# RWKV-7 chunk scan: N·A and the KX·V product made in the inversion, two hops a chunk, and the inner inverse in Horner form

**Profiler page.** One profiled execution on the slowest core, in us unless ns is written; L12 is line 12 of the kernel. 1 busy time (PEld: TensorE's weight loads), 2 busy tenths in 40 slices (PEclk: granted clock), 3 DMA queues, 4 the chain that ended last, 5 costly groups with the idle time before them and its releaser, 6 DMA issues. The chain is left out here.

```text
span 4217.2 us, 85220 instructions
## 1 busy us (share of the span) xinstructions
PE 3944.5 (94%) x36213; PEld 3629.2 (86%) x36213; DVE 2359.7 (56%) x4632; ACT 1541.6 (37%) x2869; POOL 154.7 (4%) x152
## 2 busy tenths in 40 slices
PE   8999999999989999889978999969989899999998
PEld 4889999999988888889977777769869889999997
DVE  4445656332278886348877777545632464444446
ACT  3113232231177554334326666534411441111112
POOL 0000000000001111010000000000011000000000
PEclk9999999999999999999989999989998999999999
DMA  5323223233355554555641111042323031111112
GB/s 209 83 90 93 90 89 98 80 97 113 114 148 144 147 163 134 168 152 176 215 159 35 42 34 35 21 169 98 103 80 114 27 110 46 48 43 49 42 31 83
DMA packets 375321, 418.74 MB, mean 99 GB/s; under 512 B 50250, under 2 KB 317052, under 8 KB 374076
## 3 DMA queue, kind: packets, MB, share of 16 engines
q1 hardware_dynamic: 362703, 368.14, 28.6%
q0 software_dynamic: 7632, 27.84, 2.2%
q10 hardware_dynamic: 4608, 17.30, 1.0%
HBM read 289.10 MB, written 121.77 MB: 97 GB/s over the span
## 5 line engine op out<-in xcount | busy, mean ns | idle before, releaser
L245 PE MATMUL bank<-xn_hi,pw_whi 128*128 128x352 f32 (+1 forms) x2184 | 735.4, 337 | 20.6 <-PEq L54 8.8
L245 PE MATMUL bank<-xn_hi,pw_wlo 128*128 128x352 f32 (+1 forms) x2184 | 711.7, 326 | 0.0
L245 PE MATMUL bank<-xn_lo,pw_whi 128*128 128x352 f32 (+1 forms) x2184 | 711.3, 326 | 0.0
L245 PEld LDWEIGHTS bank<-xn_hi,pw_whi 128*128 128x128 f32 (+1 forms) x2184 | 417.1, 191 | 38.8 <-issue 24.2
L245 PEld LDWEIGHTS bank<-xn_lo,pw_whi 128*128 128x128 f32 (+1 forms) x2184 | 418.4, 192 | 3.3 <-issue 2.2
L245 PEld LDWEIGHTS bank<-xn_hi,pw_wlo 128*128 128x128 f32 (+1 forms) x2184 | 416.9, 191 | 1.3
L258 ACT ACTIVATE ring<-bank 128x352 f32<-128x352 f32 (+1 forms) x273 | 125.8, 462 | 505.5 <-PE bank L245 505.0
L3147 PE MATMUL bank<-bx_hi,bp_whi 128*128 128x384 f32 (+1 forms) x768 | 274.7, 358 | 28.2 <-DVE bx_lo L3208 17.1
L1789 PE MATMUL bank<-sum_x_hi,pw_whi 128*128 128x352 f32 x768 | 255.0, 332 | 39.5 <-DVE sum_x_lo L1768 23.9
L3772 PE MATMUL bank<-bx_hi,bp_whi 128*128 128x384 f32 (+1 forms) x768 | 251.2, 327 | 4.7 <-issue 4.7
L3772 PE MATMUL bank<-ml_hidden_hi,bp_whi 128*128 128x384 f32 (+1 forms) x768 | 254.5, 331 | 0.0
(11 more groups left out here) (693 smaller groups left out, 10366.1 us busy)
## 6 DMA issues: line engine op xcount, KB each, us to landing
ring<-in_w_in_dram SPq DMA_DIRECT2D x90, 512.0 KB, 5.0
proj_scratch<-ring SPq DMA_DIRECT2D x66, 528.0 KB, 2.9
m_seg<-acum_scratch SPq DMA_DIRECT2D x32, 512.0 KB, 6.7
ring<-in_mlp_w_dram SPq DMA_DIRECT2D x16, 1024.0 KB, 5.5
ring<-in_mlp_w_dram SPq DMA_DIRECT2D x32, 512.0 KB, 3.4
gates_scratch<-ring SPq DMA_DIRECT2D x24, 528.0 KB, 4.5
merged_scratch<-sum_gate ACTq DMA_DIRECT2D x24, 528.0 KB, 5.0
m_raw<-proj_scratch SPq DMA_DIRECT2D x24, 512.0 KB, 5.8
```

What stands on the lines that cost most here:

```text
L245: last = self.nc.tensor.matmul(ps[0:n, 0:m], w[:, q, 0:n], self.pair[x][:, q, t0:t0 + m], start=q == 0 and j == 0, stop=q == KD - 1 and j ...
```

**Starting point.**

| | before |
|---|---|
| time, median of 3 runs | 4218.8 us (4216.9 to 4219.01) |
| profiled execution's own time | 4218.97 us |
| its span | 4217.2 us |
| TensorE matmul busy over the span | 3944.5 us (94%) |
| first and last start of the 128 state evacuations (L1486) | 2255.5 and 2746.4 us |
| 2400 to 2460 us: PE, DVE, ACT busy | 56.77, 42.87, 40.39 us of 60 |
| granted TensorE clock in that stretch | 1.00 |

**Computes.**

```python
def rwkv7_recurrence(r, w, k, v, a, b, s0):
    # S_t = S_{t-1} diag(w_t) + (S_{t-1} a_t) b_t^T + v_t k_t^T ;  y_t = S_t r_t
    def step(s, inp):
        r_t, w_t, k_t, v_t, a_t, b_t = inp
        sa = jnp.einsum('bhij,bhj->bhi', s, a_t)
        s = s * w_t[:, :, None, :] + sa[..., None] * b_t[:, :, None, :] + v_t[..., None] * k_t[:, :, None, :]
        return s, jnp.einsum('bhij,bhj->bhi', s, r_t)
```

**Patch.** Two more steps than before are taken in the inversion, which has 13 in place of 11. The eighth power and the product with it go: the inner inverse is made by three products with the fourth power (`eighth`, `twelfth`, `whole`), and D4 is not kept. The step `cross1` also turns AR with the identity, `cross2` also makes KX·V, and a new step `through` makes N·A. In the scan U comes from two products added in one bank, (N)(KX V) and (N A)(ST), and is moved out once, by VectorE; R and its hop are gone.

```diff
--- before.py
+++ after.py
@@ -1109,8 +1109,8 @@
 
 HEADS = (slice(0, 64), slice(64, 128))
 
-INVERSION = [("gram", "v"), ("rows_kb", "a"), ("rows_vd", "a"), ("square", "va"), ("fourth", "va"), ("eighth", "va"), ("by8", "v"),
-             ("turn", "va"), ("cross1", "v"), ("cross2", "v"), ("cross3", "v")]
+INVERSION = [("gram", "v"), ("rows_kb", "a"), ("rows_vd", "a"), ("square", "va"), ("fourth", "va"), ("eighth", "v"), ("twelfth", "v"), ("whole", "v"),
+             ("turn", "va"), ("cross1", "va"), ("cross2", "va"), ("cross3", "v"), ("through", "a")]
 STEPS = {p + (0 if s == 0 else 2 * s + 1): (s, p) for s in range(len(INVERSION)) for p in range(2)}
 EACH = {w: sum(w in who for _, who in INVERSION) for w in "va"}
 
@@ -1317,19 +1317,23 @@
                 heads(mm, b0[:, q], A, x.D[:, i, :], start=True, stop=True)
                 last = heads(mm, b1[:, q], x.D[:, i, :], A, start=True, stop=True)
             elif step == "fourth":
-                heads(mm, b0[:, q2], x.A2[:, i, :], x.DY[:, i, :], start=True, stop=True)
+                heads(mm, b0[:, q], x.A2[:, i, :], x.DY[:, i, RC:2 * RC], start=True, stop=True)
                 last = heads(mm, b1[:, q], x.DY[:, i, 0:RC], x.A2[:, i, :], start=True, stop=True)
-            elif step == "eighth":
-                heads(mm, b0[:, q], x.A4[:, i, :], x.X[:, i, :], start=True, stop=True)
-                last = heads(mm, b1[:, q], x.D4[:, i, :], x.A4[:, i, :], start=True, stop=True)
-            elif step == "by8":
-                last = heads(mm, b0[:, q], x.A8[:, i, :], x.X[:, i, :], start=True, stop=True)
+            elif step in ("eighth", "twelfth", "whole"):
+                last = heads(mm, b0[:, q], x.A4[:, i, :], (x.X if step == "eighth" else x.W)[:, i, :], start=True, stop=True)
             elif step == "turn":
                 heads(mm, b0[:, q], x.O[:, i, :], x.X[:, i, :], start=True, stop=True)
                 last = heads(mm, b1[:, q], x.X[:, i, :], v.eye, start=True, stop=True)
+            elif step == "cross1":
+                heads(mm, b0[:, q], x.F[:, i, :], x.G[:, i, :], start=True, stop=True)
+                last = heads(mm, b1[:, q], AR[:, 0:RC], v.eye, start=True, stop=True)
+            elif step == "cross2":
+                heads(mm, b1[:, q], x.F[:, i, :], v.N[:, w, c, :], start=True, stop=True)
+                last = swapped(mm, b0[:, q], v.KX[:, w, c, 0:RC], V, start=True, stop=True)
+            elif step == "cross3":
+                last = heads(mm, b0[:, q], x.F[:, i, :], v.N[:, w, c, :], start=True, stop=True)
             else:
-                y = x.G[:, i, :] if step == "cross1" else v.N[:, w, c, :]
-                last = heads(mm, (b1 if step == "cross2" else b0)[:, q], x.F[:, i, :], y, start=True, stop=True)
+                last = heads(mm, b1[:, q], x.A2[:, i, :], v.N[:, w, c, :], start=True, stop=True)
         last.then_inc(self.pes[p], 1)
 
     def vector(self, dve, r, slot, read):
@@ -1358,12 +1362,11 @@
         elif step == "square":
             last = copy(x.DY[:, :, 0:RC], view(b0))
         elif step == "fourth":
-            copy(x.D4[:, :, :], wide(b0)[:, :, 0:RC])
             dve.wait_ge(self.vs[p], evacuated(r, s - 1, "v"))
-            last = tt(x.X[:, :, :], wide(b0)[:, :, RC:2 * RC], x.DY[:, :, RC:2 * RC], ALU.add)
-        elif step in ("eighth", "by8"):
+            last = tt(x.X[:, :, :], view(b0), x.DY[:, :, RC:2 * RC], ALU.add)
+        elif step in ("eighth", "twelfth", "whole"):
             dve.wait_ge(self.vs[p], evacuated(r, s - 1, "v"))
-            last = tt(x.X[:, :, :], view(b0), x.X[:, :, :], ALU.add)
+            last = tt((x.X if step == "whole" else x.W)[:, :, :], view(b0), x.X[:, :, :], ALU.add)
         elif step == "turn":
             last = copy(x.F[:, :, :], view(b0))
         else:
@@ -1392,10 +1395,14 @@
             last = copy(x.A2[:, :, :], b1)
         elif step == "fourth":
             last = copy(x.A4[:, :, :], b1)
-        elif step == "eighth":
-            last = copy(x.A8[:, :, :], b1)
+        elif step == "turn":
+            last = copy(x.G[:, :, :], b1)
+        elif step == "cross1":
+            last = copy(x.A2[:, :, :], b1)
+        elif step == "cross2":
+            last = copy(v.KX[:, r % 2, c, 0:RC], b0)
         else:
-            last = copy(x.G[:, :, :], b1)
+            last = copy(v.AR[:, r % 3, c, 0:RC], b1)
         last.then_inc(self.as_[p], 1)
 
 
@@ -1405,10 +1412,9 @@
     def __init__(self, k, v):
         self.k, self.v, self.nc = k, v, k.nc
         S = lambda n: k.sem(f"rs_{n}")
-        self.r_mm, self.r_off, self.u_mm, self.u_off, self.s_mm, self.s_off, self.read = (
-            S("r_mm"), S("r_off"), S("u_mm"), S("u_off"), S("s_mm"), S("s_off"), S("read"))
+        self.u_mm, self.u_off, self.s_mm, self.s_off, self.read = S("u_mm"), S("u_off"), S("s_mm"), S("s_off"), S("read")
         self.y_off, self.turned, self.t_off, self.out = S("y_off"), S("turned"), S("t_off"), S("out")
-        self.kx_mm, self.vk_mm, self.st_mm, self.kv_mm = S("kx_mm"), S("vk_mm"), S("st_mm"), S("kv_mm")
+        self.vk_mm, self.st_mm, self.kv_mm = S("vk_mm"), S("st_mm"), S("kv_mm")
 
     def updates(self, r, c):
 
@@ -1436,18 +1442,17 @@
                     if r:
                         pe.wait_ge(self.y_off, r)
                 if n % 16 == 0:
-                    swapped(mm, both[:, 0:RC], KX[:, 0:RC], V, start=True, stop=True).then_inc(self.r_mm, 1)
+                    heads(mm, both[:, 0:RC], N, KX[:, 0:RC], start=True, stop=True).then_inc(self.u_mm, 1)
                 else:
                     if c == 0:
-                        swapped(mm, both[:, 0:RC], KX[:, 0:RC], V, start=True, stop=False).then_inc(self.kx_mm, 1)
+                        heads(mm, both[:, 0:RC], N, KX[:, 0:RC], start=True, stop=False)
                     pe.wait_ge(self.s_off, self.updates(r, c))
-                    pe.wait_ge(self.kx_mm, self.carried(n))
-                    heads(mm, both[:, 0:RC], AR[:, 0:RC], ST, start=False, stop=True).then_inc(self.r_mm, 1)
+                    heads(mm, both[:, 0:RC], AR[:, 0:RC], ST, start=False, stop=True).then_inc(self.u_mm, 1)
                     heads(mm, state[:, 0:RC], v.eye, ST, start=True, stop=False).then_inc(self.st_mm, 1)
+                if c:
+                    pe.wait_ge(self.read, n)
                 swapped(mm, o, V, KX[:, RC:2 * RC], start=True, stop=False).then_inc(self.vk_mm, 1)
             elif sub == 1:
-                pe.wait_ge(self.r_off, n + 1)
-                heads(mm, both[:, 0:RC], N, v.R, start=True, stop=True).then_inc(self.u_mm, 1)
                 pe.wait_ge(self.vk_mm, n + 1)
                 if n % 16:
                     heads(mm, o, ST, AR[:, RC:2 * RC], start=False, stop=False)
@@ -1455,13 +1460,12 @@
                 elif r:
                     pe.wait_ge(self.t_off, r // 2)
                 swapped(mm, state[:, 0:RC], K, V, start=n % 16 == 0, stop=False).then_inc(self.kv_mm, 1)
-            else:
                 pe.wait_ge(self.u_off, n + 1)
                 pe.wait_ge(self.kv_mm, n + 1)
                 heads(mm, state[:, 0:RC], B, v.U, start=False, stop=True).then_inc(self.s_mm, 1)
                 heads(mm, o, v.U, BR, start=False, stop=True).then_inc(self.read, 1)
                 if c < 7:
-                    swapped(mm, both[:, 0:RC], v.KX[:, w, c + 1, 0:RC], v.V[:, z, c + 1, :], start=True, stop=False).then_inc(self.kx_mm, 1)
+                    heads(mm, both[:, 0:RC], v.N[:, w, c + 1, :], v.KX[:, w, c + 1, 0:RC], start=True, stop=False)
         elif slot == 24 and w:
             pe.wait_ge(self.s_off, self.updates(r, 8))
             heads(mm, state[:, 0:RC], v.ST[:, 0, :], v.eye, start=True, stop=True).then_inc(self.turned, 1)
@@ -1471,17 +1475,14 @@
             return
         v, c, sub = self.v, slot // 3, slot % 3
         if c < 8 and sub == 0:
-            dve.wait_ge(self.r_mm, 8 * r + c + 1)
-            self.nc.vector.tensor_copy(v.R[:, :], self.k.bank[0][:, 0:RC]).then_inc(self.r_off, 1)
+            dve.wait_ge(self.u_mm, 8 * r + c + 1)
+            self.nc.vector.tensor_copy(v.U[:, :], self.k.bank[0][:, 0:RC]).then_inc(self.u_off, 1)
 
     def scalar(self, act, r, slot, stored):
         if not 0 <= r < ROUNDS:
             return
         v, c, sub = self.v, slot // 3, slot % 3
         if c < 8 and sub == 1:
-            act.wait_ge(self.u_mm, 8 * r + c + 1)
-            self.nc.scalar.activation(v.U[:, :], self.k.bank[0][:, 0:RC], ACT.Copy).then_inc(self.u_off, 1)
-        elif c < 8 and sub == 2:
             act.wait_ge(self.s_mm, 8 * r + c + 1)
             self.nc.scalar.activation(v.ST[:, (c + 1) % 2, :], self.k.bank[1][:, 0:RC], ACT.Copy, scale=v.PC[:, r % 3, c:c + 1]).then_inc(self.s_off, 1)
         elif slot == 24:
@@ -2238,7 +2239,7 @@
         v.F = [r0[:, 3072:3584], r0[:, 3584:4096]]
         v.KX = r1[:, 0:2048].rearrange("p (w c n) -> p w c n", w=2, n=2 * RC)
         v.y = r1[:, 3072:4096].rearrange("p (w t) -> p w t", w=2)
```

(8 more changed lines are left out.)

**Forecast.** TensorE's issue order was taken to bound the stage. 15 overlapped rounds x (0.9 - 1.2 - 0.3) = -9 us, the last round 5 us less and the first some 2 us more sum to -12 us: 4207 us, range 4186 to 4229.

**Outcome.** New time over old: 1.0111, so slower.

The changed kernel takes 4266.72 us (median; 4262.6 to 4266.92) against 4218.91 us for the kernel before in the same job: ratio 1.0111, 95% interval 1.0094 to 1.0129. The forecast was 4207 us.

A forecast was written before the change was run, and what follows sets the result against it.

The forecast's parts named there:

- A hop less saves 1.2 us a round, and the late steps fill idle slots for 0.3.: Overlapped rounds: one ScalarE hop goes, estimated 1.2 us a round; two late steps fill slots 23 to 27, 0.3 us.
- One pair of 64x64 products a chunk more, 0.9 us a round.: TensorE's work: 24 ordinary pairs a chunk after 23, 0.9 us more a round, 14 us over 15 overlapped rounds.
- The last round, scanned alone, gains 5 us.: Last round: the R hop is 0.66 us of a chunk's 2.07 us, so eight chunks take 5 us less.
- The first round: First round, inverted alone: two steps more in its chain, some 2 us more.
- The narrow Horner steps may wait: Inversion: removed hop's waits reappear before narrower Horner steps, 14 us of products stays, 4229 us; slower by over 0.2%: 0.20.

**Why the prediction was wrong.**

The forecast was 12 us faster, and the kernel is 48 us slower.

**The main cause, which the forecast did not have.** The change puts the product K·V straight ahead of B·U. (K·V is the product of K and V, B·U that of B and U; both are terms of the new state.) Both add to the same columns of one PSUM bank from different quadrants of TensorE, so the code has B·U wait until K·V is complete. In every chunk TensorE starts nothing for 0.40 us ahead of B·U (the median over a 370 us stretch; B·U starts 0.36 to 0.46 us behind the start of K·V's last pass), where matmuls in a row start 0.06 us apart; in the kernel before an inversion step stood in between. With K·V issued a chunk ahead, into the bank before the product of the state with the identity, the changed kernel took 4235.66 us, 31 us less; with the second hop put a slot later, so that an inversion step stands there again, 4238.73 us, 28 us less; and the kernel before took 24 us more (4242.03 us) when K·V alone was put right ahead of B·U. So 24 to 31 of the 48 us are this wait, each number good to 7 to 10 us either way by the intervals of the two times it is taken from. By the 15 overlapped rounds of the profiled executions alone, the two removals give back 22 of the 38.8 us, and the insertion costs 17. That the program has to order them is what the Trainium skill says too: different row tiles cannot use one PSUM bank at the same time, and software must keep them apart (TensorEngine Tiling (Array Packing), Gotcha 1: PSUM Pressure). What the ordering costs is the traces' number.

**"A hop less saves 1.2 us a round, and the late steps fill idle slots for 0.3."** This step failed: the forecast took the wait behind a hop as removed with the hop, had no term for the wait of B·U for K·V, and did not look at what then stands side by side in TensorE's order. Waits rose by 1.8 us a round, from 3.6 to 5.4. Even without the wait for K·V (the product a chunk ahead) they are 3.5 us, as many as before: the waits for R, U and the state went down, and waits of the inversion's own steps came, 1.7 us a round where there were 0.1. No run takes these apart, but the largest can be read. Once a round ScalarE is taken for 2.35 us by a table load and two wide activations, and the moves behind them come late. In the kernel before, TensorE then waits for the move of the state, with K·V ahead for that of an inversion step (start and duration in us; the waits are those of TensorE from 2400 to 2600 us, some six rounds; the kernel before first, then the one with K·V ahead):

```profile
2420.71 1.28 ACT L1215 ACT_TABLE_LOAD   x1
...
2423.32 0.30 ACT L1486 ACTIVATE r_ST<-bank,r_PC 128x64 f32<-128x64 f32 x1
```

```profile
PE bank L1125 <- ACT r_ST L1486: 4.7, 7, 0.8
```

```profile
2425.91 1.28 ACT L1215 ACT_TABLE_LOAD   x1
...
2428.26 0.36 ACT L1386 ACTIVATE r_inv<-bank 128x256 f32<-128x256 f32 x1
```

```profile
PE bank L1125 <- ACT r_inv L1386: 4.2, 5, 0.9
```

The last numbers are the waits in all, their count and the longest: some 0.7 us a round both times. Most of this wait did not go with the hop; it only changed its name.

**"One pair of 64x64 products a chunk more, 0.9 us a round."** The size of the work held: TensorE's time outside the waits rose from 27.0 to 27.8 us a round. What it costs the kernel was measured by itself: the kernel before with one useless pair more took 4229.11 us, 9 us more, and the kernel with K·V ahead took 11 to 13 us less (4224.36 us) with one pair left out, where the forecast had 14 us. So the 17 us by which the kernel with K·V ahead is still slower than before are the net added pair (9 to 13 us) and 4 to 8 us that no run took apart, and that are hardly clear of the noise.

**"The last round, scanned alone, gains 5 us."** The step was mis-sized. The moves of the state in the last round (ScalarE's timeline after) are 1.83 us apart at first, where they were 2.06: 0.23 us a chunk, not 0.66. The wait for K·V stands in this chain too, but that it makes the difference is not shown: with K·V a chunk ahead the same two moves are 1.94 us apart. The forecast also took the full clock for all eight chunks; it falls to half inside this round, in both kernels, and a chunk then takes 2.37 us where it took 2.58.

```profile
2776.73 0.31 ACT L1487 ACTIVATE r_ST<-bank,r_PC 128x64 f32<-128x64 f32 x1 [1.83 <-PE bank L1126]
2778.56 0.31 ACT L1487 ACTIVATE r_ST<-bank,r_PC 128x64 f32<-128x64 f32 x1 [1.52 <-PE bank L1126]
...
2783.07 0.31 ACT L1487 ACTIVATE r_ST<-bank,r_PC 128x64 f32<-128x64 f32 x1 [2.06 <-PE bank L1126]
2785.44 0.31 ACT L1487 ACTIVATE r_ST<-bank,r_PC 128x64 f32<-128x64 f32 x1 [2.06 <-PE bank L1126]
```

From the first to the last move of that round it is 16.7 us after and 18.2 us before, a gain of 1.5 us. The first round, for which the forecast added 2 us, came out near that: from its first matmul (L1172) to the first move of the state it is 49.3 us after and 47.6 us before.

**"The narrow Horner steps may wait", the other side.** It was named as the way to a slower kernel, at 4229 us, and it was not the way: the Horner form alone in the kernel before took 4217.89 us, ratio 0.9999 (0.9989 to 1.0009). The waits rose by 0.7 us a round, about as much as the saved products gave (0.8), and 0.3 to 0.6 of the 0.7 stood in front of inversion steps, by the rule of the count.

**The rest of the 48 us.** The profiled executions are 48.0 us apart. The stage's rounds, counted over 15 of them, take 38.8 us more; its first matmul comes 3.4 us later, ahead of anything that the change touches; the remaining 5.8 us are behind the last round's opening.

**What to carry to other kernels.**

When a hop is taken out of a chain that shares an engine with other work, write down the engine's new order and look at each pair of instructions that have become neighbours: a wait for a completed matmul shows little behind a step of other work (0.3 us a round here with the second hop a slot later) and leaves TensorE standing for 0.34 us each time without one, 128 times here, or 44 us, of which 24 to 31 reached the kernel's time. A wait that leaves the profile's rows is not gone while another chain runs on the same engine; forecast the whole round's waits, not the hop's. Work added to an engine that still waits can cost less than its own time, here 9 to 13 us of 15.

**What was unexpected of the hardware.**

In the kernel after, the matmul that waits for one on other quadrants of TensorE starts 0.36 to 0.46 us behind the start of the last pass it waits for, at the full clock. In the waits of the profile this shows as little as 0.17 to 0.20 us each, as the records of the two overlap; the weight load's row shows more of it (13.6 us in 200 us against 5.1).

The granted clock falls inside the last round, in both kernels. These are stretches of that round after, then before:

```profile
core 0: us, PE busy (x) PEld busy (x) DVE busy (x) ACT busy (x) POOL busy (x), PEclk, DMA share, GB/s
2775.00:2779.00 4.00, 2.90 (x72) 2.17 (x74) 0.79 (x3) 0.63 (x2) 0.00 (x0) 1.00 0.19 70
2779.00:2783.00 4.00, 3.39 (x61) 2.58 (x62) 0.45 (x2) 0.31 (x1) 0.00 (x0) 0.56 0.00 0
2783.00:2787.00 4.00, 3.69 (x59) 2.82 (x58) 0.45 (x2) 0.63 (x2) 0.00 (x0) 0.50 0.02 4
```

```profile
core 0: us, PE busy (x) PEld busy (x) DVE busy (x) ACT busy (x) POOL busy (x), PEclk, DMA share, GB/s
2727.00:2731.00 4.00, 2.58 (x72) 1.87 (x72) 0.36 (x2) 1.08 (x4) 0.00 (x0) 1.00 0.20 70
2731.00:2735.00 4.00, 3.09 (x62) 2.31 (x58) 0.45 (x2) 0.76 (x3) 0.00 (x0) 0.54 0.00 0
2735.00:2739.00 4.00, 3.29 (x62) 2.58 (x60) 0.44 (x2) 0.85 (x3) 0.00 (x0) 0.50 0.01 4
```

Where TensorE has only the scan left, its clock goes from 2.4 to 1.2 GHz (in the 4 us ahead of the fall its matmuls were busy for 2.90 us after and 2.58 us before), and a chunk takes 2.37 us in place of 1.83 after, 2.58 in place of 2.06 before.
